# A new order of the steps of the mixers' threads on TensorE, ScalarE and VectorE

## The edit

The strings of three engines change; no thread gains or loses a step, and all other code is as it was. In both layers of the first mixers TensorE takes the conv pieces `v4` and `v5` one after the other ahead of `k7`, `v6` ahead of two steps of the retention, `x0` between two steps of the retention, and `x1` (a branch piece) ahead of the first step `d12` of the level solve; until now `x1` stood three steps of `d` behind it. ScalarE takes the key factors `n6` and `n7` ahead of a rounding and of a projection's copy, and the tap `v2` and two roundings ahead of their former neighbours. In the second mixers VectorE takes the last two steps of `k` (a key's rotation and scaling) ahead of one split.

```diff
--- before.py
+++ after.py
@@ -32,12 +32,12 @@
 LEAD = 2
 LAST = 2
 LATER = (3, 6, 6, 10, 10, 11, 12, 4, 5)
-TENSOR_A = "bbgbbcbbc cgcccgcgqc cccgqqgcc ccqckbbqq kvvkkqqkd ddddddkddd dvdhvkkvhv hhvvhhxhdh ddhhdxdhdd hdddddxddx dddddxddxx ddddxdxddd dxdfxdddxd ddxddxfddd dxxxxxdxdx xxxddxdxfx fxxxxx"
-SCALAR_A = "yybyygbygy yycyiycgyy qcyygiynyc iqqgycginy byyciqyngc yiyncyqiyq yybkdnynqy dvyiqyknnd ydkyuyyvku yyyhyhvyhy vhhhydhhhy dhhydhhdhh huxygdduyy ddxdddyfdy yfxddyydyf dyyxfdyydy xyyyyxdyxy ydfdydxyff dffxyfxyfy yxyfyx"
+TENSOR_A = "bbgbbcbbcc gcccgcgqcc ccgqqgcccc qckbbqqkvv kkqqkddddd ddkddddvdh vkvvkhvhhv hxhhxdhddh hddhddhddd ddxddxdddd dxddxxdddd xdxddddxdf xdddxdddxd dxfddddxxx xxdxdxxxxd dxdxfxfxxx xx"
+SCALAR_A = "yybyygbygy yycyiycgyy qcyygiynyc iqqgycginy byyciqyngc yiyncyqiyq yybkdnynqy dvyiqnnykd ydkyuyyvyy vkuyhyhyhy vhhhydhhhy dhhydhhdhh huxygdduyy ddxdddyfdy yfxddyydyf dyyxfdyydy xyyyyxdyxy ydfdydxyff dffxyfxyfy yxyfyx"
 VECTOR_A = "yyyooygyyo oygyoocyyc yyyycycncy yynycycyyy nyddnyoyny cyynyonnyd ddddgvyddd yyhvdydyyy vhhyhvhhhy hhhyddyddy hhhhhhdddy dydddydxyd ddydydyxdd dyydyddyxy dyydfydxyy ddyyfyfyyf ffyyffffyy fyyyyf"
 TENSOR_B = "hhhgmhaaha aaaahggmga aaamamhall hamalmlmha mhahahnmha ahnaann"
 SCALAR_B = "yyhyhvyygy hyyhpyyhpy hhhypykmyh gkyypkykmm ymhayytlay hltmtwmham nthnwanhtn wtwnnnn"
-VECTOR_B = "hyyhvyvgyg yyhyychddy dkdyyhycgg dygkkykmkk yyykkhmdcx myhaycmxdy mayhhcdhch cxchmamnxz anznnzz"
+VECTOR_B = "hyyhvyvgyg yyhyychddy dkdyyhycgg dygkkykmkk yykkyhmdcx myhaycmxdy mayhhcdhch cxchmamnxz anznnzz"
 
 def small_layout():
     cols, at = {}, 0
```

## The program it belongs to

```python
# D_MODEL 1024, SEQ 256, DEPTH 2, float32
def mixer_block(h, ...):                      # the first mixers
    u = rmsnorm(h, g_norm)
    proj = u @ w_in                           # 1024 x 9280
    q, k = rotary(rq), rotary(rk)
    o = retention(q, k, v)                    # 4 heads, chunks of 64
    y_ret = (norm(o) * silu(rg)) @ w_br_ret
    qkv = silu(causal_conv(gqkv, conv_w))
    q, k = l2norm(gq), l2norm(gk)
    o = gated_delta_rule(q, k, v, g, beta)    # 8 heads: a triangular solve for each chunk
    y_gdn = (rms(o) * silu(gz)) @ w_br_gdn
    merged = sigmoid(mg_ret) * y_ret + sigmoid(mg_gdn) * y_gdn
    return h + merged @ w_out

def first_block(x, ...):
    for i in range(2):
        h = mixer_block(h, ...)
        h = h + (swiglu(u, ...) if i == 0 else moe(u, ...))   # 8 experts, top 2
        h = h + sigmoid(rmsnorm(h) @ w_ple_gate) * (p @ w_ple)
    return rmsnorm(h, norm_final)

def second_block(x, ...):
    for l in range(2):
        u = rmsnorm_2(x, norm1_g[l]) @ w_in[l]                # 1024 x 3648
        # the second mixers; the keys and queries of the attention are normed and rotated
        mix = concat(mlstm_mixer(...), diff_attention(...), hgrn2_mixer(...))
        x = x + mix @ w_out[l]
        x = x + square(relu(rmsnorm_2(x) @ w_up[l])) @ w_down[l]
    return x

def reference(x, ...):
    return second_block(first_block(x, ...), ...)
```

## Baseline

| | |
|---|---|
| time, median of 3 | 2148.45 us (2146.89 to 2151.06) |
| profiled execution, its own time | 2150.2 us |
| its span | 2148.4 us |
| PE busy | 2093.5 us (97%) |
| DVE busy | 1531.5 us (71%) |
| ACT busy | 1362.3 us (63%) |
| POOL busy | 65.5 us (3%) |
| mean granted clock of TensorE | 0.992 |
| chain that ended last | PE 82%, ACT 8%, DVE 6%, POOL 2%, issue 2% |

### Profiler output for the unedited kernel

One profiled execution on the slowest core, in us unless ns is written; L12 is line 12 of the kernel. 1 busy time (PEld: TensorE's weight loads), 2 busy tenths in 40 slices (PEclk: granted clock), 3 DMA queues, 4 the chain that ended last, 5 costly groups with the idle time before them and its releaser, 6 DMA issues.

```text
span 2148.4 us, 37210 instructions
## 1 busy us (share of the span) xinstructions
PE 2093.5 (97%) x15410; PEld 1954.1 (91%) x15410; DVE 1531.5 (71%) x2199; ACT 1362.3 (63%) x1879; POOL 65.5 (3%) x102
## 2 busy tenths in 40 slices
PE   8998999999999999999999999999999999999999
PEld 7988999999989889998888888888879999979999
DVE  6766556766477675565999999976867665886664
ACT  6764565554467755656877777776766545776553
POOL 0003000000000130000000000000000000000000
PEclk9999999999999999999999999999999999999999
DMA  7424345666554343454989999954415565424554
GB/s 273 147 92 127 102 149 181 183 182 195 177 165 149 96 147 103 148 184 154 357 328 325 331 333 330 346 207 144 139 58 178 186 196 163 159 78 136 190 191 133
DMA packets 126450, 400.62 MB, mean 186 GB/s; under 512 B 26048, under 2 KB 26432, under 8 KB 126272
## 3 DMA queue, kind: packets, MB, share of 16 engines
q1 hardware_dynamic: 126272, 398.14, 55.5%
HBM read 395.72 MB, written 2.36 MB: 185 GB/s over the span
## 4 chain that ended last, share of the span: by engine, by line
PE 82%; ACT 8%; DVE 6%; POOL 2%; issue 2%; DMA 0%; SPq 0%; ACTq 0%; DVEq 0%; POOLq 0%
PE ps L493 81%; DVE wlo L2176 2%; ACT whi L1399 2%; ACT arena L1409 2%; ACT scr L1409 2%; DVE arena L2184 1%; ACT L1409 1%; DVE arena L2176 1%; POOL arena L3154 1%; ACT L1403 1%; POOL arena L3157 1%; DVE h L2176 1%; DVE scr L2176 1%; ACT rst L1409 1%; PE ps L1083 0%
## 5 line engine op out<-in xcount | busy, mean ns | idle before, releaser
L2176 DVE TENSOR_TENSOR wlo<-raw,whi 128x1024 fp32r<-128x1024 f32 (+2 forms) x622 | 745.8, 1212 | 282.1 <-ACT whi L1399 276.9
L1399 ACT ACTIVATE whi<-raw 128x1024 fp32r<-128x1024 f32 (+2 forms) x622 | 642.8, 1042 | 318.9 <-PE ps L493 310.3
L493 PE MATMUL ps<-uh,whi 128*128 128x256 f32 x2240 | 643.6, 287 | 11.0 <-DVE arena L2184 4.2
L493 PE MATMUL ps<-uh,wlo 128*128 128x256 f32 x2240 | 631.5, 282 | 0.0
L493 PE MATMUL ps<-ul,whi 128*128 128x256 f32 x2240 | 625.1, 279 | 0.0
L493 PE MATMUL ps<-arena_r,whi 128*128 128x256 f32 x2720 | 474.8, 279 | 2.8 <-DVE arena_r L2176 1.9
L493 PEld LDWEIGHTS ps<-uh,whi 128*128 128x128 f32 x2240 | 419.5, 187 | 24.0 <-issue 14.7
L493 PEld LDWEIGHTS ps<-ul,whi 128*128 128x128 f32 x2240 | 421.2, 188 | 4.2 <-issue 3.8
L493 PEld LDWEIGHTS ps<-uh,wlo 128*128 128x128 f32 x2240 | 418.8, 187 | 0.0
L493 PEld LDWEIGHTS ps<-arena_r,whi 128*128 128x128 f32 x2720 | 412.2, 188 | 5.8 <-DVE arena_r L2176 3.4
L493 PE MATMUL ps<-arena_r,wlo 128*128 128x256 f32 x1360 | 377.2, 277 | 0.0
(11 more groups left out here) (183 smaller groups left out, 2211.0 us busy)
## 6 DMA issues: line engine op xcount, KB each, us to landing
raw<-stream SPq DMA_DIRECT2D x586, 512.0 KB, 4.2
arena<-stream SPq DMA_DIRECT2D x64, 512.0 KB, 5.9
CO<-stream SPq DMA_DIRECT2D x44, 512.0 KB, 5.7
raw<-stream SPq DMA_DIRECT2D x32, 384.0 KB, 4.7
arena<-stream SPq DMA_DIRECT2D x20, 384.0 KB, 4.1
CO<-stream SPq DMA_DIRECT2D x12, 384.0 KB, 4.5
CO<-const SPq DMA_DIRECT2D x3, 683.0 KB, 6.9
h<-xT SPq DMA_DIRECT2D x4, 256.0 KB, 6.7
```

Source lines behind the costliest of these rows:

```text
L493: return self.e.matmul(o, l, r, start=start, stop=stop, skip_group_check=True)
L1399: self.e.activation(M.whi[:, b:b + n], M.raw[a][:, 0:n], ACT.Copy).then_inc(K.sem("weight_hi"), 1)
L2176: return self.e.tensor_tensor(o, a, b, op)
```

## On the chip

The edit cost 1.7% of the run time.

| | before | after |
|---|---|---|
| time, median | 2148.85 us | 2185.3 us (2185.06 to 2188.82) |
| ratio | | 1.0168, 95% interval 1.0154 to 1.0182 |
| span of the profiled execution | 2148.4 us | 2183.3 us |
| PE busy | 2093.5 us | 2099.9 us |
| PE idle (span less busy) | 54.9 us | 83.4 us |

Of the 34.9 us between the spans, 28.5 are idle time of TensorE. The other 6.4 are the same 15410 matmuls taking longer, which goes with the lower clock.

The account below looks back on a forecast made before the run. The prediction took TensorE to bound the kernel, with gains only from its idle time and the clock. It summed 2 x (1.5 + 1.8 + 1.1) = 8.8 us and predicted 2139.5 us, range 2133 to 2146.

Parts of the forecast that it names:

- TensorE bounds the kernel: Whole kernel: PE busy 2093.5 of 2148.4 us, so a new order can win only from idle time and the clock.
- ScalarE's last two key factors taken first: First mixers: PE's 1.56 us wait for a key's factor goes, about 1.5 us won for each layer; decays and loads come earlier.
- The level solve (the delta rule's triangular solve) held by GpSimd and the DMA: First mixers: GpSimd and the DMA pin the solve, so filling the first two waits only moves idle time to the third.
- A branch piece moved ahead of the solve: First mixers: 24 matmuls, some 2.8 us, leave; 1 us taken back for new waits behind the solve; net 1.8 for each layer.
- The pieces of the conv taken earlier: First mixers, ahead of the solve: filling the first two waits (2.0 and 1.5 us) only moves idle time to the third.
- a key's rotation ahead of a split: Second mixers: PE waits 1.9 us behind VectorE's chain with three splits; one goes behind the key's rotation, 1.1 us for each layer.
- The clock: Behind the first wait, one layer only: granted clock 0.69 and 0.80 may stay up, up to 4 us; nothing to 1 counted.
- The way to a time that is not faster: GpSimd's chain not earlier, branch piece leaves waits behind the solve, only the third gain stays less a clock dip: 2148 us.

## Afterwards

### Why the prediction was wrong: the moved steps waited for orders that had not moved

The prediction said 2139.5 us (2133 to 2146), faster; the kernel took 2185.3 us, 1.0168 times the time before. The main cause is the order of work across engines: 28.5 of the 34.9 us between the two profiled spans are idle time of TensorE, and 23.8 of them went again when two steps were moved up and two put back in the fixed orders of ScalarE and VectorE alone. TensorE's pieces (24 matmuls of a projection each) were moved up, but the PSUM bank of one and the low half of the weights of another come from VectorE, whose order had not moved, and there they stood behind work that itself waits for TensorE. ScalarE's key factors did run earlier, but they pushed back a copy that frees a bank. With one weight rounding on ScalarE and one split on VectorE moved up, the factors put back, and TensorE's new order kept, the time was 2158.0 us, 1.0032 (1.0011 to 1.0053), and TensorE's idle time 59.6 us, against 83.4 us in the changed kernel and 54.9 us before.

- **TensorE bounds the kernel: right.** It is busy for 96% of the changed kernel's span, and 28.5 of the 34.9 us more are its idle time.

- **ScalarE's last two key factors taken first, counted as 1.5 us won in each layer: wrong.** The prediction followed the wait of 1.56 us to its releaser and moved that up. It did not ask what the displaced steps release. The displaced copy frees the only PSUM bank of the next projection piece, so 1.56 us became 5.2 us in each layer. Alone in the kernel before, this move gave 2158.8 us, 1.0038 (1.0018 to 1.0057), and 7.9 us more idle time. Two table loads came with it in each layer. One of them, of 1.28 us, lies inside the wait, since the copy's Silu now stands between two uses of exp and ln. The Trainium skill, "ScalarE: Activation LUTs", section "What ACT_TABLE_LOAD costs", states 1283 ns for the load and some 1380 ns of drain on top. Of these the load shows here (1.28 us), but the next instruction starts 0.01 us behind its end, so by this trace, which decides here, the whole switch takes 1.3 us. Nor did the work behind the factors come 1.5 us earlier, as the prediction had it: in the first layer of the changed kernel GpSimd's first product starts at 155.09 us where it had started at 153.74, and the block loads that the solve needs have landed by 200.85 us where they had by 200.38.

- **The level solve (the delta rule's triangular solve) held by GpSimd and the DMA, so that work ahead of it only fills a fixed wait: true before, wrong in the changed kernel.** Before, TensorE starts the solve at 200.51 us, 0.13 us behind the landing of the loads. In the changed kernel the loads are 0.5 us later and TensorE 15.6 us later, in the first layer, so that nothing but TensorE's own waits sets its start and they count in full: 5.2, 0.7, 0.7, 3.6, 2.3 and 5.1 us. The prediction took it for granted that the waits ahead would be filled.

- **A branch piece moved ahead of the solve, counted as 2.8 us won less 1 us for new waits in each layer: wrong in sign.** The piece needs the low half of its weights from VectorE, whose order has that split behind three retention steps, and these wait for the two retention steps that TensorE takes just ahead of the piece. The split starts at 210.00 us and the piece at 211.27. Moved alone in the kernel before, the piece turned a DMA wait of 2.1 us into a split wait of 2.3 us and left waits of 1.05 and 1.00 us where it had stood as cover: 2163.0 us, 1.0063 (1.0043 to 1.0082), 4.8 us of it idle time. With it put back in the changed kernel, idle time fell by 7.7 us and the time was 2172.65 us. The prediction had counted on 1 us of new waits behind the solve, where there are 2; the wait for the split it had left out.

- **The pieces of the conv taken earlier, which were to fill a wait: wrong.** The wait ahead of the last pair of these pieces went from 2.0 to 3.6 us in each layer. Their bank is freed by VectorE's taps (terms of the convolution) of the pair before, which stand behind a split, whose rounding stands on ScalarE behind a copy, which waits for a projection piece that TensorE now takes later. With this rounding ahead of the copy and the branch piece's split ahead of the three retention steps, both waits (3.6 and 5.1 us) were gone and the time was 2168.0 us, 1.0086 (1.0057 to 1.0114) in place of 1.0168. The two edits were made together; what each is worth in time is not shown.

- **In the second mixers, a key's rotation ahead of a split, counted as 1.1 us in each layer: no gain.** TensorE's wait there is 1.88 and 1.89 us before, and the same after. That VectorE holds it up was right, the last link was not. The rotation and scaling end with the row that has `rst` in it; TensorE waits for the row behind it, a product for the level scores of another thread, and in both orders that row stands behind all three splits. VectorE and TensorE, before and then after:

```profile
1544.99 0.69 DVE L2176 TENSOR_TENSOR arena<-arena,rst 128x512 f32<-128x512 f32 x1
1545.60 0.68 DVE L2176 TENSOR_TENSOR arena<-arena 128x512 f32<-128x512 f32 x1
...
1546.34 2.79 PE L493 MATMUL ps<-arena 64*128 64x128 f32 x24 [1.88 <-DVE arena L2176]
```

```profile
1579.71 0.69 DVE L2176 TENSOR_TENSOR arena<-arena,rst 128x512 f32<-128x512 f32 x1
1580.32 1.22 DVE L2176 TENSOR_TENSOR wlo<-raw,whi 128x1024 fp32r<-128x1024 f32 x1
1581.46 0.69 DVE L2176 TENSOR_TENSOR arena<-arena 128x512 f32<-128x512 f32 x1
...
1582.20 1.71 PE L493 MATMUL ps<-arena 64*128 64x128 f32 x24 [1.88 <-DVE arena L2176]
```

- **The clock, said to give up to 4 us and counted as nothing to 1 us won: it went the other way.** Its mean fell from 0.992 to 0.987, and the same matmuls took 6.4 us more. The first layer's dip behind the first wait stayed (0.66 from 140 to 150 us, 0.69 before) and was shorter (1.00 from 150 to 160 us, 0.80 before); in the second layer, where the kernel before ran at 1.00, the clock is 0.66 from 752 to 762 us. A cause of its own this is not shown to be: it follows longer idle stretches here, but it also fell in a stretch where nothing had changed (0.74 against 1.00 from 740 to 760 us, with the branch piece alone moved). It is not the main part of the loss either: two executions of the kernel before with a mean clock of 0.987, measured beside two of the other runs, took 2155.7 and 2156.8 us, and three of the changed kernel with the same clock 2185.1 to 2185.5 us.

- **The way to a time that is not faster was too mild.** It named banks, copies and table loads behind the solve and gave 2148 us. The longest waits, of 5.2, 3.6 and 5.1 us in each layer, lay ahead of the solve.

What stays open: the changed kernel with the rounding and the split moved up and the factors put back has 4.7 us more idle time than the kernel before. It has waits of 3.7 us for VectorE's scores in the retention and of 2.05 us behind the solve in each layer, and no run took them apart. TensorE's new order was not run with the old orders of the other engines.

### What to carry to other kernels

When a step is moved up on one engine of a kernel with fixed orders, list everything it waits for (its inputs, the PSUM bank or buffer it overwrites, its prepared weights), and for each of them find the releasing step in the other engine's order and what stands ahead of it there. If that includes work which needs the mover's own engine, the move makes a round trip: here 5.1 us for a piece of 2.8 us. Ask the same of the step that was pushed back, since somebody may wait for it too: here a displaced copy turned a wait of 1.56 us into one of 5.2 us. And take a wait's releaser by the exact instruction (which tile, which thread), not by the engine and line.

### What the runs showed of the hardware

The granted clock differs between executions of one and the same kernel, and their times go with it. Of the kernel before, all on one chip, executions at a mean clock of 0.994 took 2142.4 and 2145.1 us, four at 0.990 took 2148.4 to 2151.9 us, and two at 0.986 took 2156.9 and 2160.7 us. The Trainium skill, "TensorE: Matmul & The Clock Gate", section "What's actually happening", calls the clock's onset run-variable, as the chip's view of activity is not aligned with the kernel's start; these runs show that the clock varies, and not why. For a change worth 0.3% it means that medians of three or four executions can mislead (the changed kernel with the factors back: 2182.1 us against 2185.3 us, where idle time had fallen by 9.1 us), and that idle time and PE busy are better read apart.

The clock can also hide a wait. In the profiled execution with the key factors moved alone, the first layer's wait was 3.6 us longer, and TensorE still started the piece behind the retention's first steps at 184.93 us (184.90 before): from 150 to 160 us it had a clock of 1.00 and 84 matmuls in place of 0.80 and 68.
